# A fused FFN and mixer pipeline on eight cores: ScalarE's order within a slot, SiLU first or mixers' work first

**Profile.** One profiled execution on the slowest core, in us unless ns is written; L12 is line 12 of the kernel. 1 busy time (PEld: TensorE's weight loads), 2 busy tenths in 40 slices (PEclk: granted clock), 3 DMA queues, 4 the chain that ended last, 5 costly groups with the idle time before them and its releaser, 6 DMA issues.

```text
span 3127.0 us, 46486 instructions; the slowest of 8 cores (3101.2 to 3127.0 us)
## 1 busy us (share of the span) xinstructions
PE 2827.9 (90%) x12760; PEld 1277.9 (41%) x12760; DVE 1531.3 (49%) x2265; ACT 1836.0 (59%) x2998; POOL 278.0 (9%) x402
## 2 busy tenths in 40 slices
PE   7899899989899898855798999999999999999997
PEld 3344343434344343321343444444444444444443
DVE  4245555555555555475265644535435425415442
ACT  3245757566657565563766557376486586588321
POOL 1102021110202021203000000000000000000000
PEclk9999999999999999977899999999999999999998
DMA  9995756575756666424163453724524524423664
GB/s 177 229 238 166 192 166 198 156 196 160 188 165 170 179 168 180 131 90 124 59 193 97 162 183 121 227 92 147 182 82 154 166 74 148 150 72 102 206 208 145
DMA packets 177411, 488.13 MB, mean 156 GB/s; under 512 B 22856, under 2 KB 23368, under 8 KB 176328
## 3 DMA queue, kind: packets, MB, share of 16 engines
q1 hardware_dynamic: 154416, 400.15, 40.5%
q0 software_dynamic: 22176, 83.97, 13.6%
q10 hardware_dynamic: 576, 1.05, 0.1%
HBM read 438.48 MB, written 108.27 MB: 175 GB/s over the span
## 4 chain that ended last, share of the span: by engine, by line
PE 63%; DMA 12%; DVE 10%; ACT 7%; issue 6%; POOL 1%; SPq 1%; DVEq 0%; ACTq 0%; POOLq 0%
PE ps L1031 22%; PE ps L1046 17%; PE ps L1002 7%; PE ps L1011 7%; PE ps L1056 5%; DMA AR<-gu1b 5%; PE ps L1117 3%; DMA AR<-gu 2%; DMA AR<-dn 2%; DMA AR<-h 2%; DVE AR L1684 2%; DVE AR L1531 1%; DVE AR L1534 1%; PE ps L987 1%; DMA AR<-xT 1%
## 5 line engine op out<-in xcount | busy, mean ns | idle before, releaser
L1031 PE MATMUL ps<-AR 128*128 128x512 bf16 x5632 | 1369.2, 386 | 103.5 <-DMA AR<-gu1b 36.8
L1031 PEld LDWEIGHTS ps<-AR 128*128 128x128 bf16 x5632 | 552.2, 99 | 787.0 <-issue 186.0
L1228 ACT ACTIVATE AR<-ps 128x512 bf16<-128x512 f32 (+3 forms) x1152 | 623.7, 566 | 196.3 <-PE ps L1002 156.7
L1046 PE MATMUL ps<-AR 128*128 128x512 bf16 x2816 | 725.1, 381 | 13.0 <-DMA AR<-dn 7.8
L1002 PE MATMUL ps<-AR 96*128 96x512 bf16 (+4 forms) x1152 | 426.3, 370 | 61.9 <-ACT AR L1228 53.0
L1011 PE MATMUL ps<-AR 128*96 128x512 bf16 (+3 forms) x1152 | 425.7, 370 | 4.4 <-DVE AR L1687 2.3
L1046 PEld LDWEIGHTS ps<-AR 128*128 128x128 bf16 x2816 | 274.5, 98 | 328.8 <-issue 26.5
L1751 DVE SCALAR_TENSOR_TENSOR AR<-AR,ps 128x512 f32<-128x512 f32 x176 | 120.6, 685 | 405.2 <-ACT AR L1427 404.0
L1708 DVE TENSOR_TENSOR AR<-AR,ps 128x512 bf16<-128x512 f32 x176 | 120.5, 686 | 385.4 <-ACT AR L1365 233.1
L1684 DVE RECIPROCAL AR<-ps 32x512 f32<-32x512 f32 x52 | 174.4, 3354 | 241.6 <-PE ps L1011 240.8
L1188 ACT ACTIVATE AR<-ps 128x512 f32<-128x512 f32 x192 | 113.9, 593 | 209.6 <-PE ps L1117 106.3
(11 more groups left out here) (132 smaller groups left out, 2270.0 us busy)
## 6 DMA issues: line engine op xcount, KB each, us to landing
AR<-gu2b SPq DMA_DIRECT2D x176, 512.0 KB, 4.0
AR<-gu1b SPq DMA_DIRECT2D x132, 512.0 KB, 6.7
AR<-dn2b SPq DMA_DIRECT2D x128, 352.0 KB, 3.0
AR<-dn1b SPq DMA_DIRECT2D x112, 352.0 KB, 3.4
h<-AR SPq DMA_DIRECT2D x128, 256.0 KB, 4.3
AR<-h SPq DMA_DIRECT2D x128, 256.0 KB, 4.4
AR<-xT SPq DMA_DIRECT2D x116, 256.0 KB, 6.7
AR<-woutb SPq DMA_DIRECT2D x32, 512.0 KB, 4.4
```

The costliest lines, as they stand in the source:

```text
L1031: ins = e.matmul(ps, lhsT=Wv[:, o:o + 128], rhs=XN[kc], start=kc == 0, stop=kc == 7)
L1046: ins = e.matmul(ps, lhsT=Wv[:, o:o + 128], rhs=HID[j], start=j == 0, stop=j == 21)
L1228: e.activation(out=pt(a, t)[:, qlo:T], in_=ps[:, qlo:T], func=AF.Exp, scale=SCALE).then_inc(s_p, 1)
```

**Old kernel.**

| what | value |
|---|---|
| time, median of 3 runs | 3133.04 us (3117.76 to 3294.02) |
| profiled execution: its time, span of its slowest core | 3129.3 us, 3127.0 us |
| spans of the 8 cores | 3101.2 to 3127.0 us |
| granted TensorE clock, means of the cores | 0.960 to 0.966 of full speed |
| TensorE busy | 2827.9 us (90%) |
| ScalarE busy | 1836.0 us (59%) |
| VectorE busy | 1531.3 us (49%) |
| GpSimd busy | 278.0 us (9%) |
| the chain of work that ended last | PE 63%, DMA 12%, DVE 10%, ACT 7%, issue 6% |

**Computes.**

```python
h = x
f = swiglu(rms_norm(h, g_ffn1_pre), w_ffn1_gate, w_ffn1_up, w_ffn1_down)
h = h + 0.5 * rms_norm(f, g_ffn1_post)
m = hybrid_mixer(rms_norm(h, g_mix_pre), ...)    # RG-LRU group | MLA group, one output projection
h = h + rms_norm(m, g_mix_post)
f = swiglu(rms_norm(h, g_ffn2_pre), w_ffn2_gate, w_ffn2_up, w_ffn2_down)
h = h + 0.5 * rms_norm(f, g_ffn2_post)

def swiglu(x, w_gate, w_up, w_down):             # hidden width 2816 = 22 blocks of 128
    return (silu(x @ w_gate) * (x @ w_up)) @ w_down
```

**Patch.** In the first FFN's tiles, ScalarE's program in a slot has the mixers' functions (`first_part` for each active tile) ahead of the slot's SiLU instead of behind it. Everything else, the other engines' programs too, is as it was.

```diff
                 for n in range(NT):
                     for s in range(SLOTS):
+                        for i, v in active(n, s):
+                            first_part(i, v)
                         if s < 22:
                             J = 22 * n + s
                             e.wait_ge(s_g, J + 1)
                             if J >= 2:
                                 e.wait_ge(s_hid, J - 1)
                             e.activation(out=SG[J % 2], in_=bank(("g", n, s)), func=AF.Silu).then_inc(s_si, 1)
-                        for i, v in active(n, s):
-                            first_part(i, v)
```

**Outcome.** The edit cost 4.3% of the run time.

The kernel after takes 3258.18 us (median of 4 runs, 3256.5 to 3260.75). Its ratio to the kernel before is 1.0426, 95% interval 1.038 to 1.0471: slower by about 133 us.

The account below looks back on a forecast made before the run. TensorE was taken as the bound in slots 0 to 21 of the first FFN's tiles. 10 us plus some 6 less about 3 gave 13 us a tile, 78 us in six tiles: 3210 us, range 3150 to 3265 us.

Parts of the forecast that it names:

- a ring: First FFN, slots 0 to 21: SiLU, product, VectorE's and ScalarE's mixer work, closed in every slot instead of once in two.
- nine steps from slot 2 to 11: First FFN's tiles after the change: steps from product to product laid out from the rows, in all 57.7 us.
- 13 us a tile: Net loss claimed for each first FFN tile from the second on, 78 us in six full tiles.
- 10 us more: Slots 2 to 11 of a first FFN tile: 57.7 us laid out against 47.7 us before, a 4.1 us weights stop included.
- The lead that three banks give TensorE: First FFN's tiles: TensorE's lead over the later SiLUs was to take back about 3 us a tile.
- the forecast's 6: Slots 12 and 14 to 16 of a first FFN tile, with the same pattern, were to add some 6 us.
- The number of tiles: The loss per first FFN tile was counted for six full tiles, all on the path.
- The strongest counter-case: Mixer work fills ScalarE's idle time during gate products, banks absorb later SiLUs: about 3130 us; chance of within 2% 0.39.

**Why the direction was right and the size was not.**

**What sets the time after.** The forecast said that SiLU, product, VectorE's mixer work and ScalarE's mixer work form a ring, a closed loop of waits, that was closed once in two slots and is now closed in every slot. That is the cause. ScalarE's in-order program holds the SiLU behind functions that wait for VectorE's mixer work of the slot before, and that work stands behind the product that needs the slot before's SiLU. With the functions fed by VectorE put back behind the SiLU, and those fed by TensorE left ahead of it, the kernel ran at 0.9991 of before; with them alone ahead it ran at 1.0223. Both of these kernels also load ScalarE's tables less often (24 and 22 times a tile against 28). That bounds the first result only by 5.1 of 24.0 us a tile, but leaves open how the half of the loss that is missing in the second is shared between functions and loads. With VectorE's convolution cut from 3.2 to 0.6 us by leaving out three of its four taps, and ScalarE's program unchanged, the step with it in the ring fell from 9.3 to 6.7 us.

**The ring's steps.** The forecast laid out nine steps from slot 2 to 11 as 57.7 us. They took 59.5 us, and no step is off by more than 0.7 us (9.3, 7.4, 3.7, 7.4, 6.5, 6.9, 6.8, 7.9, 3.6 against 9.0, 7.3, 3.8, 7.2, 5.8, 6.7, 6.6, 7.7, 3.6). This part of the sum stood; what it was compared with did not, as the first term below shows.

**Where the sum failed.** The forecast was 13 us a tile and 3210 us, with a range of 3150 to 3265 us; measured were 22.8 us a tile and 3258 us. By the ratio, 1.0426 of 3133.04 us, that is 3266.5 us, just above the top of the range. Two terms were mis-sized, one had no ground, and one was left out:

- *"10 us more" from slot 2 to 11.* It was 15.4 us (59.5 less 44.1). The 47.7 us of before was one tile of one core, with a 4.1 us stop for weights in it; the mean over five tiles and eight cores is 44.1 us. Subtracting that tile's 47.7 us booked its stop as if the ring would absorb one like it in every tile; the stops for weights are uneven, 14 to 37 us in all over the first FFN by core. This accounts for 3.6 of the 5.4 us; the ring's own steps, 1.8 us longer than laid out, for the rest.
- *"The lead that three banks give TensorE takes back about 3."* It took back nothing to be seen. The steps from slot 11 to 17 add 5.1 us (28.89 to 33.95 us), near the forecast's 6 before this deduction (a term a little too large), and the steps behind them, to the next tile, add 0.3 us more. The likely reason, which no run tests by itself: banks let TensorE run ahead of a SiLU that is late once, and do not help where the ring itself is longer than the slot, slot after slot.
- *Left out: slot 1 to 2.* ScalarE's Tanh and Exp behind VectorE's sigmoid are in the ring there as well: 6.3 us in place of 4.2.

Together: 15.4 for 10, 5.1 for 6, 0 for -3, 2.1 for 0, and some 0.3 in the remaining steps (rounded means): 22.8 for 13. The number of tiles was right: five full ones and the 21 us of the last.

**The strongest counter-case** was that ScalarE's mixer work would move into the idle time in which the gate product is made, at no cost. It holds for the functions that TensorE feeds (with only those ahead, and four loads a tile fewer, nothing was lost), and they are the larger half of ScalarE's mixer work in those slots (about 29 of 52 us a tile, an estimate from the durations in the trace). It fails for those that VectorE feeds, because what they read isn't there yet: ScalarE waited 247.7 us for VectorE at the four places where it reads VectorE's results.

**What was lost and what came back.** TensorE's waits for the SiLU grew by 124 us on the profiled cores (20.2 to 143.8 us), while its stops for weights fell by 33 us (36.8 to 3.7), and its matmul busy time rose by 29 us (2827.9 to 2856.8). Part of that last figure is a lower clock after stops, told below; in the stretch read there it lay beside the ring and did not lengthen it.

**What to carry to other kernels.**

When two in-order engines hand work back and forth across slots, write the ring down: which instruction of this slot waits for which of the slot before, on either engine, and how many slots one round spans. Put what frees the critical engine's buffer ahead of anything that waits for the other engine's side work; what the critical engine itself has already fed may go first, where it fills an idle stretch. Compare a laid-out ring with the mean of many tiles and cores, never with one tile that has a stop of another kind in it.

**What the runs showed of the hardware.**

After one of the longest stops the matmuls run at half the clock for a while. TensorE after, same tile, core 5:

```profile
891.96 3.57 PE L1031 MATMUL ps<-AR 128*128 128x512 bf16 x8 [5.25 <-ACT AR L1367]
...
899.40 1.89 PE L1031 MATMUL ps<-AR 128*128 128x512 bf16 x8 [0.56 <-ACT AR L1367]
```

The windows view of the two moments (busy us of each engine, then the granted clock, DMA share, GB/s):

```profile
891.90:895.60 3.70, 3.64 (x9) 1.34 (x10) 2.41 (x4) 1.31 (x2) 0.55 (x1) 0.50 0.10 35
...
899.40:901.30 1.90, 1.90 (x9) 0.87 (x10) 1.35 (x3) 0.34 (x1) 0.00 (x0) 1.00 0.00 0
```

Eight matmuls took 3.57 us at a granted clock of 0.50, the 1.2 GHz level, after 5.25 us without work; eight others 7.4 us later, behind a stop of 0.56 us, took 1.89 us at 1.00, the 2.4 GHz level. By the Trainium skill, "TensorE: Matmul & The Clock Gate", section "Wait — 56ns, not 53.3ns?", matmuls of 512 columns start 426.7 ns apart at the lower level and 215.7 ns at the upper; eight would be 3.4 and 1.7 us, an estimate from these figures. The trace's 3.57 and 1.89 us lie close to it; they hold the modelled end of the last matmul as well. This cost did not lengthen the ring here: the slow matmuls were over at 895.53 us, before the SiLU of their slot was due, which at 898.65 us came straight behind its table load at 897.36, with no wait for TensorE.

A change of ScalarE's function table cost 1.3 us between one function and the next: L1175's load begins at 887.29, right behind the copy that started at 886.64, and its function at 888.59. The Trainium skill, "ScalarE: Activation LUTs", section "What ACT_TABLE_LOAD costs", states about 1283 ns for the load and about 1380 ns more for a drain with every change of set. The load's 1.28 us agrees; the drain is not seen in these chains, and the measurement decides. By the Trainium skill's sum in that section the step from slot 2 to 3, which holds two changes, would be some 12 us, an estimate; it was 9.3.
